# Three of the eighteen modulation blocks of a decoder layer move into its prompt attention loop

## What was changed

Positions 13, 14 and 15 (the last three of the four blocks of the second FFN's shift and scale) are all multiplied inside the head loop, at heads 1, 5 and 9, and turned by DVE at heads 3, 7 and 11; the scale vector of the third norm (`scales(2)`) is formed at head 14. Their weights are loaded into the idle ring (buffers 0, 1 and 2) just ahead of the loop. So position 13 leaves the end of the first FFN, position 14 the place ahead of the loop, and position 15, its load and its turn leave the output projection. Positions 16 and 17 stay. A clear of `zbuf` on POOL moves to the start.

```diff
-ADA_SLOT = [0, 1, 2, 3, 4, 5, 3, 4, 5, 3, 4, 5, 3, 6, 0, 3, 5, 6]
-ADA_FRONT, ADA_FFN, ADA_ATTN = 4, 14, 15
-ADA_BANK = [6, 2] * 5 + [6, 7, 6, 7, 1, 6, 3, 7]
+ADA_SLOT = [0, 1, 2, 3, 4, 5, 3, 4, 5, 3, 4, 5, 3, 0, 1, 2, 5, 6]
+ADA_FRONT, ADA_FFN, ADA_ATTN = 4, 13, 16
+ADA_BANK = [6, 2] * 5 + [6, 7, 6, 7, 6, 7, 3, 7]
@@ SP, end of the first FFN
-                    [(i, c, min(n + c, 23)) for i, n in ((13, 1), (7, 7), (8, 10), (9, 14), (10, 16), (11, 20), (12, 23)) for c in range(4)])
+                    [(i, c, min(n + c, 23)) for i, n in ((7, 7), (8, 10), (9, 14), (10, 16), (11, 20), (12, 23)) for c in range(4)])
@@ SP, ahead of the attention
             ada_load(ADA_FFN)
             sp.wait_ge(w_used, 4 * Q_GATE)
+            for i in range(ADA_FFN + 1, ADA_ATTN):
+                ada_load(i)
@@ SP, output side
-            ada_load(ADA_ATTN + 1)
+            ada_load(ADA_ATTN)
             pair_stage(Q_AO, wview(x["w_attn_out"].rearrange("h d n -> (h d) n")), 0, 4)
             pair_stage(Q_CO, wview(x["w_conv_out"]), 0, 4)
             sp.wait_ge(w_used, 4 * Q_CO)
-            ada_load(ADA_ATTN + 2)
+            ada_load(ADA_ATTN + 1)
             wo = wview(x["w_out"])
             for i in range(2):
                 for n in range(4):
                     col = 512 * i + 256 * (n % 2)
-                    if i == 1:
-                        if n == 0:
-                            sp.wait_ge(w_used, 4 * Q_WO)
-                        ada_load(ADA_ATTN, (n,))
                     chunk(Q_WO + i, n, wo[:, 4 * (n // 2):4 * (n // 2) + 4, col:col + 256], 4, 256)
@@ POOL
             nc.gpsimd.memset(epsc[:, :], EPS).then_inc(memz, 1)
+            nc.gpsimd.memset(zbuf[:, :, 0:CW - 1], 0.0).then_inc(memz, 1)
...
             pool.wait_ge(ada_used, ADA_FFN)
-            nc.gpsimd.memset(zbuf[:, :, 0:CW - 1], 0.0).then_inc(memz, 1)
@@ DVE, ahead of the latent projection
             mod_columns(12)
-            mod_columns(13)
@@ DVE, head loop
-            mod_columns(ADA_FFN)
             mask_max(0)
             for hd in range(H):
                 if hd + 1 < H:
                     mask_max(hd + 1)
                 if hd % 4 == 1 and hd >= 5:
                     heads_out((hd - 5) // 4)
+                if hd % 4 == 3 and hd < 12:
+                    mod_columns(ADA_FFN + hd // 4)
+                if hd == 14:
+                    scales(2)
+                    own.wait()
@@ DVE, ahead of the second FFN
-            mod_columns(ADA_ATTN)
-            scales(2)
             invert(2)
             prenorm(2)
+            mod_columns(ADA_ATTN)
             mod_columns(ADA_ATTN + 1)
-            mod_columns(ADA_ATTN + 2)
@@ PE, end of the first FFN
                     early_squares(norm, 2)
                     mod_rows(12)
-                    mod_rows(13)
@@ PE, ahead of the head loop
             i_.then_inc(use_ps, 1)
-            mod_rows(ADA_FFN)
             read(pe, "qt1")
@@ PE, head loop (the wait on mod_turned moves from scores(1) to turn_state(0))
                 turn_probs(hd)
                 if hd >= 1:
                     values(hd - 1)
+                if hd % 4 == 1 and hd < 12:
+                    mod_rows(ADA_FFN + hd // 4)
@@ PE, ahead of the second FFN
             mod_rows(ADA_ATTN)
             early_squares(2, 2)
             mod_rows(ADA_ATTN + 1)
-            mod_rows(ADA_ATTN + 2)
```

More of the change, by code:

```diff
@@ L1971, in scores @@
                 b = hd % 2
-                if hd == 1:
-                    pe.wait_ge(mod_turned, ADA_ATTN)
                 if hd >= 2:
@@ L1982, in turn_state @@
                     pe.wait_ge(in_st, 32)
+                    pe.wait_ge(mod_turned, ADA_ATTN)
                 else:
```

## The computation

```python
def _adaln(c, w_ada, b_ada):
    mod = jax.nn.silu(c) @ w_ada + b_ada
    return jnp.split(mod[:, None, :], N_MOD, axis=-1)

def _decoder_layer(x, c, pos, attn_fn, conv_buf, wts):
    sf1, cf1, gf1, sm, cm, gm, sf2, cf2, gf2 = _adaln(c, wts['w_ada'], wts['b_ada'])
    h = x + 0.5 * gf1 * _swiglu(_modulate(_rmsnorm(x, wts['g_norm_ffn1']), sf1, cf1),
                                wts['w_ffn1_in'], wts['w_ffn1_out'])
    u = _modulate(_rmsnorm(h, wts['g_norm_mix']), sm, cm)
    q_a, kv_a, k_pe, glu_in, gate_logits = _split_in(u @ wts['w_in'])
    q = _mla_query(q_a, pos, wts['g_q_lat'], wts['w_uq'], wts['g_q_head'])
    kv_lat, k_rope = _mla_latent(kv_a, k_pe, pos, wts['g_kv_lat'])
    o = attn_fn(q, kv_lat, k_rope)
    a_out = jnp.einsum('bthd,hdo->bto', o, wts['w_attn_out'])
    b_out, new_buf = _conv_branch(glu_in, conv_buf, wts['w_dw'], wts['b_dw'],
                                  wts['g_conv_norm'], wts['b_conv_norm'], wts['w_conv_out'])
    g_a, g_b = jnp.split(gate_logits, N_BRANCH, axis=-1)
    merged = jax.nn.sigmoid(g_a) * a_out + jax.nn.sigmoid(g_b) * b_out
    h = h + gm * (merged @ wts['w_out'])
    y = h + 0.5 * gf2 * _swiglu(_modulate(_rmsnorm(h, wts['g_norm_ffn2']), sf2, cf2),
                                wts['w_ffn2_in'], wts['w_ffn2_out'])
    return y, kv_lat, k_rope, new_buf
```

## Where the time went without the edit

| | us |
|---|---|
| median of 3 runs (lowest to highest) | 1195.64 (1195.25 to 1195.85) |
| the profiled execution, its own time | 1195.25 |
| its span in the profile | 1193.3 |
| PE busy in the span | 1157.2 (97%) |
| DVE busy | 784.1 (66%) |
| ACT busy | 589.1 (49%) |
| POOL busy | 61.0 (5%) |

### One profiled run, no edit

One profiled execution on the slowest core, in us unless ns is written; L12 is line 12 of the kernel. 1 busy time (PEld: TensorE's weight loads), 2 busy tenths in 40 slices (PEclk: granted clock), 3 DMA queues, 4 the chain that ended last, 5 costly groups with the idle time before them and its releaser, 6 DMA issues.

```text
span 1193.3 us, 26050 instructions
## 1 busy us (share of the span) xinstructions
PE 1157.2 (97%) x9593; PEld 1105.5 (93%) x9593; DVE 784.1 (66%) x1304; ACT 589.1 (49%) x1149; POOL 61.0 (5%) x126
## 2 busy tenths in 40 slices
PE   6799999999999999999999999999998999999998
PEld 4699999999889899999999999999998998999998
DVE  1655554465665778888888888888766666555443
ACT  2454443345673855554555454554556345444432
POOL 1000000000000000101010100101010010000000
PEclk9799999999998999999999999999998999999999
DMA  9598678956433251021120202140246773555552
GB/s 330 192 313 277 192 242 298 348 181 170 129 110 104 68 154 51 26 56 42 40 60 20 80 11 69 30 121 1 71 124 206 236 254 118 183 185 178 170 189 68
DMA packets 162895, 169.84 MB, mean 142 GB/s; under 512 B 25614, under 2 KB 141073, under 8 KB 162791
## 3 DMA queue, kind: packets, MB, share of 16 engines
q1 hardware_dynamic: 162295, 167.88, 45.1%
q10 hardware_dynamic: 512, 0.82, 0.2%
HBM read 167.13 MB, written 2.49 MB: 142 GB/s over the span
## 4 chain that ended last, share of the span: by engine, by line
PE 85%; DVE 4%; ACT 3%; SPq 3%; DMA 3%; issue 2%; DVEq 0%; POOL 0%; ACTq 0%
PE PS L1684 25%; PE PS L1686 25%; PE PS L1685 25%; SPq L428 2%; PE PS L1743 2%; PE PS L2029 1%; PE PS L2054 1%; PE PS L2030 1%; DMA raw<-in_w_ffn_in 1%; DMA raw<-in_w_attn_out 1%; DMA raw<-in_w_out 1%; ACT wH L651 1%; PE PS L2025 1%; DVE oL L1608 1%; DVE wL L1056 1%
## 5 line engine op out<-in xcount | busy, mean ns | idle before, releaser
L1056 DVE TENSOR_TENSOR wL<-raw,wH 128x1024 fp32r<-128x1024 f32 (+2 forms) x208 | 246.7, 1192 | 229.4 <-ACT wH L651 228.4
L651 ACT ACTIVATE wH<-raw 128x1024 fp32r<-128x1024 f32 (+2 forms) x208 | 213.2, 1029 | 267.9 <-PE PS L1686 237.1
L1684 PE MATMUL PS<-uH,wH 128*128 128x264 f32 x1024 | 294.7, 288 | 10.9 <-DVE uL L1107 7.0
L1685 PE MATMUL PS<-uL,wH 128*128 128x264 f32 x1024 | 292.3, 285 | 0.0
L1686 PE MATMUL PS<-uH,wL 128*128 128x264 f32 x1024 | 292.0, 285 | 0.0
L1684 PE MATMUL PS<-wqH,kTH 128*128 128x336 f32 (+2 forms) x768 | 255.3, 332 | 0.0
L1686 PE MATMUL PS<-wqH,kTL 128*128 128x336 f32 (+2 forms) x768 | 246.3, 321 | 0.0
L1685 PE MATMUL PS<-wqL,kTH 128*128 128x336 f32 (+2 forms) x768 | 245.9, 320 | 0.0
L1684 PEld LDWEIGHTS PS<-uH,wH 128*128 128x128 f32 x1024 | 194.3, 190 | 13.6 <-issue 8.4
L1685 PEld LDWEIGHTS PS<-uL,wH 128*128 128x128 f32 x1024 | 194.6, 190 | 0.1
L1686 PEld LDWEIGHTS PS<-uH,wL 128*128 128x128 f32 x1024 | 194.2, 190 | 0.0
(11 more groups left out here) (296 smaller groups left out, 1568.4 us busy)
## 6 DMA issues: line engine op xcount, KB each, us to landing
raw<-in_w_ffn_in SPq DMA_DIRECT2D x88, 512.0 KB, 3.6
adaw<-in_w_ada SPq DMA_DIRECT2D x72, 512.0 KB, 6.8
raw<-in_w_ffn_out SPq DMA_DIRECT2D x32, 512.0 KB, 3.6
raw<-in_w_in SPq DMA_DIRECT2D x32, 512.0 KB, 3.9
kv<-in_cache_kv_latent SPq DMA_DIRECT2D x128, 128.0 KB, 2.0
raw<-in_w_ffn_out SPq DMA_DIRECT2D x16, 384.0 KB, 3.2
raw<-in_w_attn_out SPq DMA_DIRECT2D x8, 512.0 KB, 6.7
raw<-in_w_conv_out SPq DMA_DIRECT2D x8, 512.0 KB, 3.5
```

What stands on the lines that cost most here:

```text
L651: f(wH[:, k, 0:width], raw[:, k, 0:width], ACT.Copy).then_inc(w_hi, 1)
L1056: v.tensor_tensor(wL[:, k, 0:width], raw[:, k, 0:width], wH[:, k, 0:width].bitcast(F32), ALU.subtract).then_inc(w_lo, 1)
L1684: mm(dst, a[0], b[0], start=start, stop=False)
L1685: mm(dst, a[0], b[1], start=False, stop=False)
```

## Forecast, written ahead of the run

The head loop was taken to be bound by PE, busy 33.09 of 34.00 us. The terms +5.6 - 0.7 - 0.35 - 1.2 = +3.3 us gave 1199.0 us, range 1194.8 to 1201.0.

## Timing with the edit

Run time went up by 0.56%.

The changed kernel takes 1202.03 us (median of 6; 1199.95 to 1205.8) against 1195.66 us before (median of 6), a ratio of 1.0056 with a 95% interval of 1.0043 to 1.0069: 6.4 us slower. The profiled execution took 1201.45 us.

What follows compares the result with a forecast made beforehand.

Steps and rivals of the forecast that it cites:

- Three blocks in the loop, +5.6 us: Head loop: bound by PE, so each block lengthens it by its full PE time, 1.87 us; three add 5.6 us.
- The rival named: Head loop: bound by latency from scores to turn, blocks fall into hidden gaps, 1193.4 us; chance of faster 0.14.
- Position 14 leaves its place ahead of the loop, -0.7 us: Ahead of the head loop: PE ran it until 390.00, scores need qT, finished at 389.26; 0.7 us come back.
- Position 15's load leaves the output projection, -0.35 us: Output projection: weights no longer share the queue with that load; PE waited only 0.35 us, which comes back.
- Position 15's product leaves its place ahead of the sum of squares, -1.2 us: After the output projection: product held PE 1.87 us; end moves from 986.80 to near 985.6, 1.2 us back.
- A block beside a norm is filler, so leaving is worth nothing: Norm after the first FFN: PE idled 1.1 of 7.0 us beside position 13, so its leaving gives back nothing.

## Looking back

### Why the prediction was wrong: right about the loop, wrong about what comes back

The main cause of the slowdown is that PE sets the pace of the head loop, so each of the three blocks put there lengthens it by its whole length. With the loads and DVE's turns left in the loop and only the three products taken out, the loop took 23.91 us, as in the kernel before; with them it takes 29.94. The whole change costs 6.4 us, so the loop alone accounts for 6.0 of it, and everything else nearly cancels.

The prediction was 1199.0 us (+3.3), with an upper bound of 1201.0; measured were 1202.0. It had the direction and this cause. What it had wrong is what comes back elsewhere. Its steps one by one:

- **Three blocks in the loop, +5.6 us: right, somewhat small.** It took 1.87 us a block; a head with a block takes 2.0 us longer than one without, 6.0 us in all. Reading PE as the limit because it was busy for 33.09 of 34 us held. The rival named, that the loop is bound by latency and hides the blocks, fell.
- **Position 14 leaves its place ahead of the loop, -0.7 us: the step was right, its size was off.** The first mask comes 0.32 us earlier against the last activation of the stage before it. The forecast let the scores start at the end of the queries qT, but PE starts them 0.30 us behind that end (389.72 against 389.42 in the changed kernel).
- **Position 15's load leaves the output projection, -0.35 us: right, somewhat small.** That stage went from 25.17 to 24.56 us, 0.6 less. The chain of waits named 9.5 us of DMA there, but PE had earlier chunks to work on, and only its own idle time could come back.
- **Position 15's product leaves its place ahead of the sum of squares, -1.2 us: this step failed.** First, the diff was misread: position 16 moved up into the same place, so PE still runs a block of 1.86 us there, and the stage from the last product to the reciprocal took 4.84 us in both kernels. Second, the place is worth almost nothing even when it is empty: with position 16 put behind the sum the stage took 4.68 us, 0.16 less. The estimate let the last two squares start as soon as the residual was done, but ACT was still busy with a table load of 1.28 us and a warm-up of 0.20. The Trainium skill, page "ScalarE: Activation LUTs", section "What ACT_TABLE_LOAD costs", measures the load at about 1283 ns; the trace agrees with its 1.28 us.
- **A block beside a norm is filler, so leaving is worth nothing: this step failed, too.** The prediction said it of position 13, because PE idles there anyway, and had no term for the longer wait behind the sum of squares, where only one block is left in place of two. That PE idles there gives the gain of leaving, which is indeed nothing, but not the cost. A block less beside each of the two norms leaves PE idle for about 2.9 in place of 1.1 us, and behind such a wait the granted clock can fall from 1.00 to 0.50, so that the matmuls run at 1.2 GHz for a while. At the second FFN's start this cost 1.4 us (17.06 against 15.65), and filling the wait again, with a useless product or with position 16, gave it back exactly (15.64). That start showed a fall in the traces of all three kernels that had the long wait (1.4 us in two, 0.45 in the third), and in none of the three that had the short one, with one trace of each kernel. The Trainium skill, page "TensorE: Matmul & The Clock Gate", section "What's actually happening", has half rate as the default that activity releases; the trace agrees at this start, where the clock is 0.57 over the 4 us from 998 us, behind a wait of 2.87 us, and 1.00 where the wait was 1.12. At the latent projection the fall cost 1.5 us (24.83 against 23.32) in the profiled execution of the changed kernel, but did not come in two other kernels with the same long wait: there it is a risk, not a fixed price.

With the terms as measured the sum is +6.0 - 0.3 - 0.6 + 0 + 1.4 = +6.5 us, against 6.4 measured, with the latent projection left out. Of the 3.1 us by which the forecast was too low, position 15's product is 1.2 and the clock at the second FFN's start 1.4. That the sum comes so close is partly luck, since half-clock stretches differ from trace to trace. In the one profiled pair the latent projection's 1.5 us came back from 375 to 383 us, where the mean clock is 0.61 before and 0.85 after: the product that PE starts at 385.31 us before starts at 385.47 after. Two more such stretches exist in both kernels, in the 8 us from 864 and from 913 us before and from 868 and from 918 us after, with a mean clock of 0.79 and 0.59 before, 0.57 and 0.79 after: one is longer in one kernel, one in the other. Whether the change has a part in any of the three is not shown.

What stays open: the head loop itself fell to half clock in two of the five traces without a block ahead of it (for some 7 us with a useless product behind each norm, for some 20 us with position 13 put back beside its norm), and PE now waits 1.4 us for the queries there, which it did not before. There is one trace of the kernel before, so whether position 14 had kept the clock up there is not shown.

### What to carry to other kernels

Work has a price by place, not by size: the same 1.9 us product was free beside a norm and cost 2.0 us in a loop that its engine binds, so before moving work to a "quieter" stage, look for the stretch in which its own engine idles. Filler in such a wait is not always worthless: at the second FFN's start it kept the granted clock up for what follows, so count the idle time that is left when it goes and read the clock behind it. And an engine's wait can end only as early as the last of all that it waits for: follow the other engines' queues (here a table load ahead of the squares) before booking the time of one predecessor.

### What the runs showed of the hardware

With an extra product that nobody reads ahead of it, the start of the second FFN became faster, 15.64 in place of 17.06 us: PE's wait was 1.12 in place of 2.87 us, and the granted clock stayed at 1.00. The fall is not fixed to the code: the same wait of 2.9 us ahead of the latent projection was followed by it in one trace of three. A busy share of PE hides it entirely, since PE counts as 4.00 of 4.00 us busy at a mean clock of 0.67 as at 1.00; only the count of matmuls (20 against 28) and the clock column show it.
